# Down-projection weights on the SyncE queue, and token scaling after the gate product, in a two-layer diffusion backbone

### What is the reference?

```python
aff = softmax(h2 @ w_router)                  # tokens x 16
gates, idx = lax.top_k(aff.T, cap)            # cap 64 latent, 16 context
xe = h2[idx]                                  # h2 = rmsnorm(x) * (1 + sc2) + sh2
hid = silu(xe @ w_gate) * (xe @ w_up)         # 1024 -> 1024, per expert
ye = (hid @ w_down) * gates
x = x + g2 * zeros.at[idx].add(ye)
```

### What was edited?

The down parts are issued by SyncE, between the gate and up parts, in place of ScalarE. The wait of expert 1's third part for the first gather goes. On VectorE the scaling of the gathered tokens moves behind the product of silu(gate) and up, next to the shift, and for the loop's experts both wait for what that product waits for, in place of `gu_used`.

```diff
+                def down_parts(E):
+                    for j in range(2):
+                        sp.wait_ge(dn_used.sem, 2 * E + j)
+                        expert_part(E, 4 + j)
...
                 for j in range(4):
-                    if j == 2:
-                        sp.wait_ge(gathered.sem, gathered.at(l, 1))
                     expert_part(first + 1, j, True)
                 gate_up_parts(first + 2, False, first)
                 gate_up_parts(first + 3, True, first + 1)
                 with sp.Fori(0, 5) as i:
                     E = first + 2 * i
+                    down_parts(E + 1)
                     gate_up_parts(E + 4, False, E + 2)
+                    down_parts(E + 2)
                     gate_up_parts(E + 5, True, E + 3)
+                down_parts(first + 11)
                 gate_up_parts(first + 14, False, first + 12)
+                down_parts(first + 12)
                 if l + 1 < LAYERS:
                     sp.wait_ge(col_rdy.sem, col_rdy.at(l, 1))
                     vectors(l + 1)
                     for i in range(2):
                         sp.wait_ge(gu_used.sem, 4 * (first + 13) + i + 1)
                         first_modulation(l + 1, (i,))
+                down_parts(first + 13)
                 gate_up_parts(first + 15, False, first + 14)
                 if l + 1 < LAYERS:
+                    sp.wait_ge(gu_used.sem, 4 * (first + 14))
                     first_modulation(l + 1, (2, 3))
+                down_parts(first + 14)
+                down_parts(first + 15)
...
-                def down_parts(E):
-                    for j in range(2):
-                        act.wait_ge(dn_used.sem, 2 * E + j)
-                        act.dma_start(...)
...
                 with act.Fori(1, EXP) as e:
-                    E = l * EXP + e
-                    silu_gate(E)
-                    down_parts(E)
+                    silu_gate(l * EXP + e)
...
             def tokens_turned(ch, l, e):      # after: tokens_turned(l, e)
...
-                dve.wait_ge(xq_rdy.sem, l * EXP + e)
-                scaled(ch, xq_view)
-
-            def tokens_in(E):
-
-                dve.wait_ge(gu_used.sem, 4 * E + 4)
-                shifted_in(xq_view)
+
+            def tokens_in(ch, l, e):
+
+                dve.wait_ge(xq_rdy.sem, l * EXP + e)
+                scaled(ch, xq.rearrange("p (b j) s -> p b j s", b=2))   # now multiplies, links, adds
...
                 column(first, l, 2, 1, idx_g[:, :], idx_rdy)
-                tokens_in(l * EXP)
                 times_up(l * EXP)
+                tokens_in(first, l, 1)
                 hidden_turned(l * EXP)
...
                     times_up(E)
-                    tokens_in(E)
+                    tokens_in(loop, l, e + 1)
                     hidden_turned(E)
```

More of the change, by code:

```diff
@@ L1374, in _ @@
                 A(g2r[CAP_L:SLOT, :], PS[CAP_L:SLOT, 2048:3072], ACT.Copy).then_inc(g2_rdy.sem, 1)
-                def down_parts(E):
-                    for j in range(2):
-                        act.wait_ge(dn_used.sem, 2 * E + j)
-                        act.dma_start(arena[:, (4 + j) * 4096:(5 + j) * 4096],
-                                      w_exp[bass.ds(E, 1), (4 + j) * P:(5 + j) * P, :].rearrange("a p n -> (a p) n")
-                                      ).then_inc(ewd_in[j].sem, 16)
                 silu_gate(l * EXP)
                 with act.Fori(1, EXP) as e:
-                    E = l * EXP + e
-                    silu_gate(E)
-                    down_parts(E)
+                    silu_gate(l * EXP + e)
         @block.vector
@@ L1444, in first_tokens, with tokens_turned @@
                 scaled(ch, xT_view)
-                shifted_in(xT_view)
             def scaled(ch, place):
[L1449 to L1459, removed]
+                for i, (m, op) in enumerate(((amp2[:, :, :], ALU.mult), (mod[:, 24:32, :], ALU.add))):
+                    for st, a, w in ((1, 0, CAP_L), (0, CAP_L, CAP_C)):
+                        v = m[:, :, st:st + 1].rearrange("p (b j) s -> p b j s", b=2).broadcast_to([P, 2, 4, w])
+                        rows = place[:, :, :, a:a + w]
+                        out = xe[:, :, a:a + w].rearrange("p (b j) s -> p b j s", b=2) if i else rows
+                        ins = V.tensor_tensor(out, rows, v, op)
+                    if i == 0:
+                        ch.link(ins)
                 ins.then_inc(xe_rdy.sem, 1)
-            xq_view = xq.rearrange("p (b j) s -> p b j s", b=2)
-            def tokens_turned(ch, l, e):
+            def tokens_turned(l, e):
                 dve.wait_ge(gathered.sem, (l * (EXP + 1) + e) * 16 + 16)
@@ L1926, in _ @@
                 column(first, l, 1, 1, idx_g[:, :], idx_rdy)
-                tokens_turned(first, l, 1)
+                tokens_turned(l, 1)
                 column(first, l, 2, 1, idx_g[:, :], idx_rdy)
-                tokens_in(l * EXP)
                 times_up(l * EXP)
+                tokens_in(first, l, 1)
                 hidden_turned(l * EXP)
@@ L1935, in _ @@
                     loop.start(l * (EXP - 1) + e - 1)
-                    tokens_turned(loop, l, e + 1)
+                    tokens_turned(l, e + 1)
                     column(loop, l, e + 2, 1, idx_g[:, :], idx_rdy)
                     times_up(E)
-                    tokens_in(E)
+                    tokens_in(loop, l, e + 1)
                     hidden_turned(E)
```

### What does the profiler show before the change?

One profiled execution on the slowest core, in us unless ns is written; L12 is line 12 of the kernel. 1 busy time (PEld: TensorE's weight loads), 2 busy tenths in 40 slices (PEclk: granted clock), 3 DMA queues, 4 the chain that ended last, 5 costly groups with the idle time before them and its releaser, 6 DMA issues. The chain is left out here.

```text
span 1896.2 us, 33744 instructions
## 1 busy us (share of the span) xinstructions
PE 1777.4 (94%) x14502; PEld 959.0 (51%) x14502; DVE 815.8 (43%) x1746; ACT 316.6 (17%) x680; POOL 200.8 (11%) x275
## 2 busy tenths in 40 slices
PE   4999989967999999999899999899599999999996
PEld 1455655432465565445355666554225655653553
DVE  2335876253242424243343458753534342424241
ACT  2223643120000000000032245531200000000000
POOL 1004200000000000000010142000000000000000
PEclk9999999987999999999899999999799999999998
DMA  9760030358999999999986300231699999999993
GB/s 385 308 233 1 1 109 34 164 210 315 400 405 401 407 398 406 401 405 397 390 324 227 133 1 1 109 128 72 240 390 407 403 400 400 403 400 402 398 399 104
DMA packets 56212, 526.68 MB, mean 278 GB/s; under 512 B 12046, under 2 KB 13694, under 8 KB 26142
## 3 DMA queue, kind: packets, MB, share of 16 engines
q1 hardware_dynamic: 40494, 375.60, 49.7%
q10 hardware_dynamic: 9312, 128.45, 16.1%
q0 software_dynamic: 6336, 21.63, 4.6%
HBM read 503.91 MB, written 24.38 MB: 279 GB/s over the span
## 5 line engine op out<-in xcount | busy, mean ns | idle before, releaser
L643 PE MATMUL PS<-arena,xe 128*32 128x512 f32 x3456 | 388.7, 604 | 11.4 <-DMA arena<-w_exp 7.6
L643 PE MATMUL PS<-ada,xe 128*32 128x512 f32 x2688 | 296.1, 595 | 4.2 <-DVE RA L1483 4.2
L643 PEld LDWEIGHTS PS<-arena,xe 128*32 128x32 f32 x3456 | 168.4, 112 | 217.4 <-issue 182.1
L659 PE MATMUL PS<-arena,hdT 128*32 128x512 f32 x1536 | 267.9, 596 | 4.6 <-DMA arena<-w_exp 4.6
L661 PE MATMUL PS<-arena,hdT 128*32 128x256 f32 x1024 | 264.6, 381 | 0.0
L643 PEld LDWEIGHTS PS<-ada,xe 128*32 128x32 f32 x2688 | 130.9, 110 | 160.0 <-issue 123.3
L1160 ACT ACTIVATE RA<-PS 128x768 f32<-128x768 f32 x32 | 26.0, 811 | 982.0 <-PE PS L643 982.0
L703 PE MATMUL PS<-arena,RB 128*128 128x512 f32 (+1 forms) x480 | 183.4, 530 | 0.0
L1470 DVE STREAM_TRANSPOSE RA<-RA 32x256 f32<-32x256 f32 x384 | 167.1, 435 | 34.8 <-DMA RA<-normed_rows,idx_g 29.0
L1483 DVE TENSOR_TENSOR RA<-RA,PS 128x768 f32<-128x768 f32 x32 | 30.5, 954 | 347.1 <-ACT RA L1160 347.1
L664 PE MATMUL PS<-arena,hdT 128*32 128x256 f32 x1536 | 157.6, 380 | 0.0
(11 more groups left out here) (291 smaller groups left out, 1807.8 us busy)
## 6 DMA issues: line engine op xcount, KB each, us to landing
arena<-w_exp SPq DMA_DIRECT2D x76, 2048.0 KB, 18.8
arena<-w_exp ACTq DMA_DIRECT2D x60, 2048.0 KB, 14.6
ada<-w_exp SPq DMA_DIRECT2D x56, 2048.0 KB, 20.1
arena<-ada_rest SPq DMA_DIRECT2D x16, 2048.0 KB, 8.2
ada<-ada_first SPq DMA_DIRECT2D x8, 2048.0 KB, 34.2
arena<-w_in SPq DMA_DIRECT2D x4, 2048.0 KB, 10.4
arena<-w_out SPq DMA_DIRECT2D x2, 4096.0 KB, 13.4
arena<-w_in SPq DMA_DIRECT2D x4, 1536.0 KB, 18.5
```

The costliest lines, as they stand in the source:

```text
L643: last = mm(PS[GRP * q:GRP * (q + 1), g * 512:(g + 1) * 512], xe[:, k, GRP * g:GRP * (g + 1)], w[:, q, :], start=(k == 0), stop=(k == KD - ...
L659: mm(PS[GRP * q:GRP * (q + 1), 1536:2048], tok(q), w[:, 0:512], start=first, **flags)
```

### How long did it take before?

| | |
|---|---|
| median of 3 runs | 1893.41 us (1892.69 to 1897.93) |
| the profiled execution, time / span | 1897.93 us / 1896.2 us |
| TensorE busy, whole span | 94% |
| 500 to 850 us (experts, layer 0): TensorE busy / granted clock / transfers | 100% / 1.00 / share 1.01, 397 to 405 GB/s |
| 1400 to 1800 us (experts, layer 1): the same | 100% / 1.00 / share 1.00 to 1.01, 395 to 407 GB/s |
| 420 to 440 us (routing, layer 0): the same | 4.20 of 20 us / 0.50 / share 0.71 |
| TensorE's waits for `w_exp` in `arena` at L643, 380 to 980 us | 7.6 us, all in the last expert |
| TensorE's wait for the first gather, each layer | 6.5 and 6.3 us |

### What was predicted before the run?

TensorE and the transfers were taken to run neck and neck, at 30.96 us per expert and about 402 GB/s. Terms of 11.5 + 11 + 3.5 = +26 us gave 1919 us, range 1902 to 1933.

### What happened to the run time?

Run time went up by 1.5%.

The changed kernel takes 1924.05 us (median of 4 runs, 1923.55 to 1924.94), the kernel before 1895.26 us (median of 4, the three above and one more): ratio 1.0152, 95% interval 1.0135 to 1.0170, that is 28.8 us more. The profiled execution of the changed kernel is not among the four; it took 1927.94 us, and its span is 1926.2 us against 1896.2.

What follows compares the result with a forecast made beforehand.

Steps and rivals of the forecast that it cites:

- VectorE's order: At each layer's first expert, scale and shift now follow the product on VectorE: +1.8 us per layer, +3.5 in all.
- One queue: In the expert loop, down parts wait behind gate and up parts, landing in 35 us against 25.6: +9.5 and +2.
- The first layer: Late in the first layer, 7.6 us are already lost on the last expert's weights, so only +2 is counted.
- The gather: At each layer's start, the first gather lands in 10.0 us under load, not 4.0: +5.5 us per layer, +11.
- The opposite outcome: In the expert loop, no down part late and the first layer's 7.6 us gone: 1886 us; chance of faster 0.07.

### Why was the prediction right, and where its terms were off?

The forecast was +26 us (1919 us) from three costs. The measured change is +28.8 us (1924.05 us), and the three costs are real: put alone into the kernel before, they take +10.6, +9.1 and +5.5 us, in sum 25.2, which agrees with the whole within the intervals. **The main cause is that the change lets bulk weight transfers stand ahead of transfers wanted sooner:** down weights behind gate and up weights in one queue (+10.6 us), and each layer's first token gather beside weight parts still in flight, two of which had been held back until it landed (+9.1 us). The third is VectorE's order at the first two experts (+5.5 us).

*One queue: forecast +9.5 in the second layer, +2 in the first; +10.6 alone.* The forecast took the mean landing of both kinds of parts, 35 us, set it against the 25.6 us between a down part's issue and its use, and charged the difference once. That down parts come late is borne out by the trace; the 35 us are not. Landing rises only to 26.7 us, which fits a TensorE that waits and so frees the places for the next parts later. Five experts of the second layer slow from 30.96 us to 32.5 to 32.8 us. There the loop loses 8.6 us and the layer's end gains 1.6, in sum +7.0 for the forecast's +9.5. With only half of one of an expert's six parts loaded, for 14 of 16 experts, the transfers keep up (they land in 9.6 to 11.0 us), and the loop's loss is gone: 433.4 us for 14 experts with one queue or two. The whole kernels then differ by 2.9 us, and their intervals overlap. So it is the backlog ahead of the down parts that costs, not the number of queues. The transfer rate is the same in either (405 GB/s in the second layer's loop with one queue, 404 with two).

The Trainium skill, "DMA: Bandwidth & Descriptors", section "Queues, rings and completion order", says that SyncE's and ScalarE's queues are rings on the same 16 DMA engines, each engine going round between the rings that have work, one packet at a time, and taking descriptors in order within a ring. The traces agree: with two queues the down parts landed in 17.2 us while gate and up parts took 44.0, and with one queue all took about 26.7.

*The first layer: +2 was nearly right in sum, and that by luck, as two of its parts were wrong and cancelled.* The forecast gave back 7.6 us, the waits at the first layer's last expert. What came back was 13.1 us: from the silu of expert 14 to that of expert 15 it was 44.03 us before and is 30.95 after. With those waits the granted clock had been lower too, 0.84 of full speed from 900 to 932 us (a mean over its two levels, 1.2 and 2.4 GHz), and the forecast counted the waits alone. Against that, 8.7 us were lost earlier in the loop, and 7.7 us at the hand-over to the second layer, which the forecast left out. There the down product of expert 14 waits 3.2 us for its weights and begins at a granted clock of 0.61, so the addition of its rows to `x_res` is issued 19.6 us after the last silu and not 14.5, and it lands in 9.9 us and not 6.1. Together +3.3 us.

*The gather: forecast +5.5 us in each layer, so +11; +5.0 and +6.7 in the profile, +9.1 for both layers when it is put in alone (5.9 to 12.3).* Six parts of 2 MB go out before it and last until after its start, where four had gone out and landed before; it lands in 10.2 us instead of 4.0. Nothing hides it, as TensorE waits for the first tokens. That the parts land sooner brings nothing: with only the weights' wait for the gather removed, the 14 experts from the third on took 447.4 and 433.4 us, against 446.5 and 433.4.

*VectorE's order: forecast +3.5, measured +5.5 alone.* The step that was too small is the price of the added wait. Scale and shift now follow the product with up, and TensorE waits 3.75 us for them instead of 2.1 us for the product, so 1.65 us more in each layer, close to the 1.8 forecast; but the gate_up behind it also ran at a granted clock of 0.87 and 0.93, in the two layers, where it had been 0.93 and 1.00, so that the stretch grew by 2.8 and 3.3 us. In both kernels with this order the clock behind the wait is 0.87 to 0.93; one profile of each is all there is. In the changed kernel the stretch grew by 1.6 and 4.2 us, so the price scatters. As forecast, the order costs nothing in the other experts, which keep 30.96 us and where about 10 us of down product cover it.

The opposite outcome that the forecast named, one queue in the order of need in which no down part is late, did not occur. Parts are issued in the order in which places come free, and a gate and up part is issued two experts ahead of its use, a down part less than one.

### What carries over to other kernels?

Where transfers run at full rate and fall behind, ask of each transfer how long it has from issue to use, and keep those with little time out of the queue that holds those with much: a second queue brought no rate here, but a landing of 17.2 us against 44.0, where one queue gave 26.7. Hold back bulk prefetch while a small transfer that an idle TensorE waits for is still to come; prefetch is early enough if it ends before its own use. Price a wait of TensorE by the time that comes back when it is gone, clock included, not by the recorded wait.

### What had not been expected of the hardware

The clock's part in short waits. Before, 7.6 us of recorded waits went with 13.1 us of lost time. A wait of 2.1 us ahead of the second gate_up was followed by a clock of 0.93 in the first layer and 1.00 in the second of the same execution, and by 1.00 in both layers where the weights' wait for the gather was taken away, so what a wait costs is not fixed by its length alone; behind waits of 3.75 us the clock was 0.87 to 0.93 in all four cases seen. What decides it was not tried.
